# Decay rows as three bf16 parts, the old state scaled by GpSimd, and softmax groups whose last two key blocks are merged

**Profile.** The page is one execution under the profiler, slowest core; times in us unless marked ns, Lnnn a source line. Parts: engine busy times, 40 slices in busy tenths (PEclk is TensorE's granted clock), DMA queues, the critical chain, the costliest instruction groups (busy, mean ns, idle before and its releaser), DMA issues.

```text
span 1696.8 us, 31128 instructions; the slowest of 8 cores (1678.9 to 1696.8 us)
## 1 busy us (share of the span) xinstructions
PE 1575.8 (93%) x12293; PEld 1007.7 (59%) x12293; DVE 1114.1 (66%) x2283; ACT 1176.7 (69%) x2272; POOL 321.4 (19%) x470
## 2 busy tenths in 40 slices
PE   2979999999999998799899999998999999999998
PEld 1667777777777776344456555554555555655554
DVE  3878999898988885234332322315787776877775
ACT  4668897988889786566698999894554443644443
POOL 2423433344333243000210000201030000100000
PEclk9789998998999998899999999999999999999999
DMA  9620220111010033424370000305996222522221
GB/s 225 125 48 1 76 76 1 51 39 63 1 51 26 2 64 55 106 76 114 67 131 2 1 2 1 89 2 147 257 176 159 71 73 100 125 81 75 75 75 63
DMA packets 61110, 126.08 MB, mean 74 GB/s; under 512 B 19976, under 2 KB 32264, under 8 KB 58916
## 3 DMA queue, kind: packets, MB, share of 16 engines
q1 hardware_dynamic: 34436, 78.95, 15.0%
q0 software_dynamic: 26528, 45.14, 14.4%
HBM read 110.68 MB, written 34.60 MB: 86 GB/s over the span
## 4 chain that ended last, share of the span: by engine, by line
PE 60%; DVE 19%; ACT 13%; DMA 4%; POOL 3%; issue 2%; SPq 0%; ACTq 0%; POOLq 0%; DVEq 0%
PE ffps L72 24%; PE coreps L72 7%; PE pO L72 6%; DVE acc L84 5%; PE dfps L72 5%; PE slot L72 5%; PE wops L72 4%; PE projps L72 3%; DVE MR L80 3%; PE dfv L72 3%; DVE uacc L84 3%; ACT MR L111 2%; ACT E L111 2%; PE pOc L72 2%; ACT L111 1%
## 5 line engine op out<-in xcount | busy, mean ns | idle before, releaser
L111 ACT ACTIVATE uacc<-ffps,pp_s 128x384 f32<-128x384 f32 (+1 forms) x264 | 165.2, 635 | 241.8 <-PE ffps L72 206.2
L111 ACT ACTIVATE PT<-slot 128x1024 bf16<-128x1024 f32 (+1 forms) x320 | 279.9, 1007 | 16.9 <-PE slot L72 16.4
L84 DVE SCALAR_TENSOR_TENSOR uacc<-ffps,pp_s,uacc 128x384 f32<-128x384 f32 (+1 forms) x528 | 271.1, 569 | 19.5 <-ACT uacc L111 19.5
L72 PE MATMUL projps<-xnT,wbuf 128*128 128x512 bf16 x768 | 190.6, 394 | 1.7 <-ACT stg L111 0.8
L84 DVE SCALAR_TENSOR_TENSOR acc<-stg,pp_s,acc 128x512 f32<-128x512 f32 x240 | 187.9, 799 | 0.8
L111 ACT ACTIVATE MR<-coreps 128x256 fp32r<-128x256 f32 (+1 forms) x320 | 137.9, 447 | 48.2 <-PE coreps L72 25.4
L72 PE MATMUL coreps<-MR,L 128*128 128x256 f32 (+3 forms) x896 | 153.2, 295 | 11.9 <-ACT L L111 3.3
L72 PE MATMUL ffps<-Wd,act 128*128 128x512 bf16 x704 | 156.6, 384 | 3.1 <-DVE act L80 3.1
L72 PE MATMUL ffps<-hnT,wup 128*128 128x386 bf16 (+2 forms) x1056 | 156.0, 309 | 1.5 <-DVE uacc L84 1.5
L72 PE MATMUL pO<-Vd,PT 128*128 128x129 bf16 x1744 | 156.3, 224 | 0.7 <-DVE PT L80 0.5
L80 DVE TENSOR_TENSOR MR<-coreps,MR 128x256 fp32r<-128x256 f32 (+1 forms) x288 | 120.2, 432 | 37.7 <-PE coreps L72 31.4
(11 more groups left out here) (251 smaller groups left out, 2751.1 us busy)
## 6 DMA issues: line engine op xcount, KB each, us to landing
out<-ht SPq DMA_DIRECT2D x48, 512.0 KB, 3.3
ht<-out SPq DMA_DIRECT2D x32, 512.0 KB, 3.6
xt<-xl SPq DMA_DIRECT2D x24, 512.0 KB, 3.6
xs<-xnT SPq DMA_DIRECT2D x8, 1024.0 KB, 4.8
wbuf<-w_in POOLq DMA_DIRECT2D x56, 128.0 KB, 5.1
xr<-xl POOLq DMA_DIRECT2D x11, 512.0 KB, 6.9
Wd<-w_down POOLq DMA_DIRECT2D x22, 256.0 KB, 12.6
wup<-w_up POOLq DMA_DIRECT2D x16, 352.0 KB, 36.0
```

The costliest lines, as they stand in the source:

```text
L72: return self.on(self.engine.matmul(*a, **k), last)
L84: return self.on(self.engine.scalar_tensor_tensor(*a, **k), last)
L111: return self.on(self.engine.activation(*a, **k), last)
```

**Timings so far.**

| quantity | value |
|---|---|
| median of 3 runs | 1696.58 us |
| profiled execution, its own time | 1698.36 us |
| its span, slowest core | 1696.8 us |
| spans of the 8 cores | 1678.9 to 1696.8 us |
| PE / DVE / ACT / POOL busy | 93% / 66% / 69% / 19% |
| granted TensorE clock, mean of the two dies | 0.971 and 0.971 |

**Reference program.**

```python
def gated_delta_rule(q, k, v, g, beta):          # chunks of C steps, 4 heads of 128
    g = cumsum(g, axis=-1)                       # log decay inside a chunk
    decay = exp(where(tril, g[..., :, None] - g[..., None, :], -inf))
    k_beta = k * beta[..., None]
    lower = where(strict, einsum('bhnid,bhnjd->bhnij', k_beta, k) * decay, 0.0)
    rhs = concatenate([v * beta[..., None], k_beta * exp(g)[..., None]], axis=-1)
    sol = triangular_solve(eye + lower, rhs)     # value, k_cumdecay
    intra = where(tril, einsum('bhnid,bhnjd->bhnij', q, k) * decay, 0.0)
    q_dec = q * exp(g)[..., None]
    k_dec = k * exp(g_last[..., None] - g)[..., None]
    def step(state, inp):
        v_new = value_i - k_cumdecay_i @ state
        o = q_dec_i @ state + intra_i @ v_new
        state = state * exp(g_last_i) + k_dec_i.T @ v_new
        return state, o

def diff_attention(q, k, v, lam):                # causal, two softmax maps of 64 per head
    p = softmax(where(causal, q @ k.T * scale, -inf))
    return (p[:, :, 0] - lam * p[:, :, 1]) @ v

# layer: u = RMSNorm(h) @ W_in; oA = RMSNorm(gated_delta_rule(silu(conv4(u)))) * silu(z)
#        oB = diff_attention(rope(RMSNorm(u))); h += concat(oA, oB) @ W_out
#        h += W_down(silu(gate) * up), [gate, up] = conv3(RMSNorm(h) @ W_up)
```

**Modification.** DeltaNet. The cumulated log decay, which the mask of decays needs along rows, was made in each chunk by fp32 matmuls with g broadcast as weights. It is now made once for a tile of 512 (in `cs`, from six copies of g that GpSimd makes, step g6), split by VectorE into three bf16 parts (pa to pf), and spread in each chunk by one bf16 matmul for each head with a selecting column. The matmuls that spread exp(g) for q (eb) are gone: ScalarE takes the exp of the unmasked rows, and a second set of matmuls (mk) writes the masked ones into the same bank. The old state is multiplied by its decay by GpSimd (sd) and VectorE adds the new part in one operation. The durations and shifts of the scheduler are others. The convolution's taps stay on VectorE. First loads: x ahead of the constants, all w_in blocks issued one after the other, the small setup later. Softmax stage: the last two key blocks of a group share one slot, one exp and one mask; pO and pOc are copied to SBUF and normalised from there; the filler matmuls are gone; rms and turn come some pairs later, and the last turn is among the W_out steps.

```diff
     def pe_cs(tt):
-        P.wait_ge(*done("g", tt))
+        P.wait_ge(*done("g6", tt))
...
-        P.matmul(ps[:, 32:48], lhsT=trif, rhs=g16, start=True, stop=True)
-        P.matmul(ps[:, 48:64], lhsT=trif, rhs=g16, start=True, stop=False)
+        P.matmul(ps[:, 32:64].rearrange("p (s j) -> p s j", s=2), lhsT=trif, rhs=g16.unsqueeze(1).broadcast_to([128, 2, 16]), start=True, stop=False)
         P.matmul(ps[:, 48:64], lhsT=identf, rhs=l16, start=False, stop=True)
-        signal(P.matmul(ps[:, 64:80], lhsT=ntrif, rhs=g16, start=True, stop=True), "cs", tt)
+        signal(P.matmul(ps[0:96, 128:256], lhsT=g6[tt % 2][:, :], rhs=trif, start=True, stop=True), "cs", tt)
+
+    def row_of(c, h, side):
+
+        i = c % 4 * 4 + h
+        return side[:, i:i + 1].to_broadcast([96, 128])
...
     def pe_ro(c):
...
         P.matmul(ps[:, :], lhsT=identb, rhs=negL, start=True, stop=False)
         for h in range(4):
-            ins = P.matmul(ps[:, hs(h)], lhsT=g_of(c, h), rhs=ntrif, start=False, stop=(h == 3))
+            ins = P.matmul(ps[:, hs(h)], lhsT=row_of(c, h, rownsel), rhs=gparts[c // 4 % 2][:, :], start=False, stop=(h == 3))
...
     def pe_r2(c):
...
+        for h in range(4):
+            ins = P.matmul(ps[:, hs(h)], lhsT=row_of(c, h, rowsel), rhs=gparts[c // 4 % 2][:, :], start=True, stop=True)
+        signal(ins, "r2", c)
+
+    def pe_mk(c):
+        ps = core_bank("r2", c)
+        P.wait_ge(*done("eb", c))
         P.matmul(ps[:, :], lhsT=identb, rhs=negT, start=True, stop=False)
         for h in range(4):
-            ins = P.matmul(ps[:, hs(h)], lhsT=g_of(c, h), rhs=trif, start=False, stop=(h == 3))
-        signal(ins, "r2", c)
-
-    def pe_eb(c):
-        ps = core_bank("eb", c)
-        pe_bank_free("eb", c)
-        P.wait_ge(*done("sx", c // 4))
-        for h in range(4):
-            ins = P.matmul(ps[:, hs(h)], lhsT=scale(c, "upto", h).to_broadcast([128, 128]), rhs=identf, start=True, stop=True)
-        signal(ins, "eb", c)
+            ins = P.matmul(ps[:, hs(h)], lhsT=row_of(c, h, rowsel), rhs=gparts[c // 4 % 2][:, :], start=False, stop=(h == 3))
+        signal(ins, "mk", c)
...
+    def act_eb(c):
         A.wait_ge(*done("r2", c))
...
+        signal(A.activation(out=E2[OWNC.index(c) % 2][:], in_=core_bank("r2", c)[:, :], func=AF.Exp), "eb", c)
...
-        signal(V.tensor_tensor(out=qdT[OWNC.index(c) % 3][:], in0=chunk(qTt, c), in1=core_bank("eb", c)[:, :], op=ALU.mult), "qd", c)
+        signal(V.tensor_tensor(out=qdT[OWNC.index(c) % 3][:], in0=chunk(qTt, c), in1=E2[OWNC.index(c) % 2][:], op=ALU.mult), "qd", c)
...
     def dve_Su(c):
...
-            V.wait_ge(*done("Sb", c - 1))
-        for h in range(4):
-            ins = V.scalar_tensor_tensor(out=S32[:, hs(h)], in0=S32[:, hs(h)], scalar=scale(c, "all", h), in1=core_bank("S", c)[:, hs(h)], op0=ALU.mult, op1=ALU.add)
-        signal(ins, "Su", c)
+            V.wait_ge(*done("sd", c))
+        signal(V.tensor_tensor(out=S32[:], in0=core_bank("S", c)[:, :], in1=S32[:], op=ALU.add), "Su", c)
...
+    def pool_sd(c):
+        G.wait_ge(*done("Sb", c - 1))
+        G.wait_ge(*done("sx", c // 4))
+        signal(G.tensor_tensor(out=heads(S32[:]), in0=heads(S32[:]), in1=each(scale(c, "all", 0, 4)), op=ALU.mult), "sd", c)
...
     def dve_pa(tt):                      # and pb, pc, pd, pf: the three parts
+        signal(V.tensor_copy(out=gparts[tt % 2][:, :], in_=core_bank("cs", tt)[0:96, 128:256]), "pa", tt)
...
+        signal(V.tensor_tensor(out=mid, in0=core_bank("cs", tt)[32:64, 128:256], in1=mid, op=ALU.subtract), "pb", tt)
...
-    pairs = [(g, kb) for g in range(1, NG) for kb in range(groups[g][2] + 4)]
+    pairs = [(g, kb) for g in range(1, NG) for kb in range(groups[g][2] + 3)]
...
+    def score_parts(p):
+
+        g, kb = pairs[p]
+        if closing(p):
+            return [(256, kb, 256), (128, kb + 1, 384)]
+        return [(pair_off(p), kb, pair_off(p))]
...
     def dve_raw(g):
...
+        V.wait_ge(at_pe.sem, at_pe.at["O0", g_last[g]])
...
+        V.tensor_copy(out=raw[:, 0:387], in_=pO[:, 0:387]).then_inc(at_dve.sem, 1)
+        V.tensor_copy(out=raw[:, 387:774], in_=pO[:, 512:899]).then_inc(at_dve.sem, 1)
+        V.wait_ge(at_pe.sem, at_pe.at["O", g_last[g]])
+        V.tensor_copy(out=raw[:, 774:1032], in_=pOc[:, 0:258]).then_inc(at_dve.sem, 1)
...
-    def pe_fill(g):
-
-        if groups[g][2] >= 12 or g == 2:
-            if g == 4:
-                return
-            P.wait_ge(at_dve.sem, at_dve.at["mix", g - 1])
-        elif g > 1:
-            return
-        for _ in range(3):
-            P.matmul(tO[:, :], lhsT=identb, rhs=I4b, start=True, stop=True)
...
     def pool_program():
...
-        for w in "kv":
+        G.wait_ge(*x_loaded(2))
+        for w in "kvqz":
             for k in range(8):
                 pool_wdn(w, k)
...
     def sp_program():
         sp_load(0)
-        SP.dma_start(out=pp[:], in_=pp_d[:, :]).then_inc(pp_in, 16)
-        sp_load(1)
         SP.dma_start(out=w1r[:], in_=nw_d[0:1, :].partition_broadcast(128)).then_inc(w1_in, 16)
         SP.dma_start(out=identb, in_=cb_d[:, 0:128]).then_inc(ident_in, 16)
-        sp_load(2)
-        sp_load(3)
-        SP.dma_start(out=posr, in_=posr_d[:, :]).then_inc(pos_in, 16)
-        SP.dma_start(out=cb[:, 128:2304], in_=cb_d[:, 128:2304]).then_inc(const_in, 16)
+        for b in range(1, 4):
+            sp_load(b)
+        SP.dma_start(out=pp[:], in_=pp_d[:, :]).then_inc(pp_in, 16)
         SP.dma_start(out=cf[:], in_=cf_d[:, :]).then_inc(const_in, 16)
+        SP.dma_start(out=cb[:, 128:2336], in_=cb_d[:, 128:2336]).then_inc(const_in, 16)
         SP.dma_start(out=pval[:], in_=pval_d[:, :]).then_inc(const_in, 16)
```

More of the change, by code:

```diff
@@ L537, in build_program @@
     step(("hmu",), "pool", 300, at + 0.2, [("hrx",)])
-    for w, late in (("g", 16000), ("k", 26000), ("v", 36000), ("q", 60000), ("z", 70000)):
+    for w, late in (("g", 12000), ("k", 21500), ("v", 30000), ("q", 39000), ("z", 47000)):
         step(("wdn", w), "sp", 1, -20, late=late)
@@ L602, in build_program @@
         at = 4 * tt - 2.9
-        step(("cs", tt), "pe", 1300, at, [("g", tt), ("lb", tt)], banks=[("core", [("sx", tt), ("sy", tt)])])
+        step(("g6", tt), "pool", 300, at, [("g", tt), ("cs", tt - 2)])
+        step(("cs", tt), "pe", 1300, at, [("g6", tt), ("lb", tt)], banks=[("core", [("sx", tt), ("sy", tt), ("pb", tt), ("pc", tt)])])
+        rows_free = [(s_, c) for s_ in ("ro", "mk") for c in range(4 * tt - 8, 4 * tt - 4)]
+        step(("pa", tt), "dve", 200, at, [("sx", tt), ("sy", tt)] + rows_free)
+        step(("pb", tt), "dve", 200, at, [("pa", tt)])
+        step(("pc", tt), "dve", 200, at, [("pa", tt), ("pf", tt - 1)])
+        step(("pd", tt), "dve", 200, at, [("pc", tt)])
+        step(("pf", tt), "dve", 200, at, [("pd", tt)])
         step(("sx", tt), "act", 250, at, [("cs", tt)] + old, table="exp")
@@ L642, in build_program @@
             a = at + 0.8
[L643 to L646, removed]
+            step(("r2", c), "pe", 1150, a, [("pb", tt), ("pf", tt), ("sy", tt), ("in", own_before(c, 2))], banks=[("core", [("E2", c)])])
+            step(("eb", c), "act", 600, a + 0.1, [("r2", c), ("in", own_before(c, 2))], table="exp")
+            step(("qd", c), "dve", 690, a + 0.2, [("eb", c), ("O", own_before(c, 3))] + q_in)
+            step(("mk", c), "pe", 220, a + 0.2, [("eb", c)])
+            step(("E2", c), "act", 1200, a + 0.2, [("mk", c), ("qd", c), ("sy", tt)], table="exp")
             step(("qk", c), "pe", 400, a + 0.4, q_in + [("E2", c), ("O", own_before(c, 3))], banks=[("core", [("in", c)])])
@@ L842, in build_program, with closing, at_walk @@
     ends = {g_last[g]: g for g in range(1, NG)}
-    LAG_RMS, LAG_TURN = 4, 9
+    LAG_RMS, LAG_TURN = 7, 11
+    def closing(p):
+        g, kb = pairs[p]
+        return kb == groups[g][2] + 2
     def pair_off(p):
         g, kb = pairs[p]
-        return max(0, (kb - groups[g][2]) * 128)
+        return max(0, min(1, kb - groups[g][2]) * 128)
+    LAST_G = NG - 1
     HALO_AT = g_last[3] + 1 + 12
-    def at_walk(halo_score, halo_exp, score, halo_value, value, fill, halo_den, halo_rec, halo_ms, rms, turn):
+    def at_walk(halo_score, halo_exp, score, halo_value, value, halo_den, halo_rec, halo_ms, rms, turn):
         score(0)
@@ L859, in at_walk @@
             if 1 <= t <= NP:
[L860 to L865, removed]
+                value(t - 1)
             if o in (0, 1, 3, 4, 6, 7, 9, 10):
@@ L892, in dve_at_walk @@
     def dve_at_walk(halo_mask, halo_raw, halo_o, halo_mix, mask, raw, osum, ssq, nrm, mix):
-        for t in range(NP + 12):
+        for t in range(NP + 13):
             o = t - HALO_AT
@@ L906, in dve_at_walk @@
                 raw(ends[t - 2])
+            if t - 9 in ends:
+                nrm(ends[t - 9])
+            if t - 2 in ends:
                 osum(ends[t - 2])
@@ L923, in slot, with value_parts @@
         return SLOT[p % 2]
+    def score_parts(p):
+        g, kb = pairs[p]
```

(107 more changed lines are left out.)

143 lines of the change are left out of this document (66 added, 77 removed), and 18 rows, old and new, of the table SPEED.

**Predicted.** The prediction took TensorE, then VectorE, to bound the DeltaNet stage and ScalarE the softmax stage. Gains of 25 us there, 4 at the start and 6 in softmax were summed to about 36, so 1659 us, range 1640 to 1681.

**After the run.** Change in run time: +0.84%.

The changed kernel takes 1712.62 us (median of 5 runs, 1705.17 to 1879.75) against 1697.0 us before in the same runs: 1.0084 times the time before, 95% interval 1.0056 to 1.0112. It is slower by some 14 us, where 1659 us was forecast.

What follows compares the result with a forecast made beforehand.

Steps and rivals of the forecast that it cites:

- Work taken off TensorE shortens the stage: DeltaNet stage: net 40 to 45 us off TensorE shortens it until VectorE binds; 500 us become about 475, minus 25.
- VectorE 4 us less: DeltaNet stage: VectorE loses four state operations a chunk (31.2 us), gains one (19 us) and small ones (about 8 us).
- moving the decay to GpSimd: DeltaNet stage: the state's decay on GpSimd, busy 37%, was to run beside the solve.
- The five small operations for each tile: DeltaNet stage: five small VectorE operations added for each of eight tiles, forecast at about 8 us.
- Engines that close don't interleave beyond some 94%: DeltaNet stage: with TensorE at about 437 of 500 us and VectorE about 443, 500 us become about 475.
- second mask: DeltaNet stage: counted among the work put on TensorE in place of the removed fp32 passes; no separate size given.
- The strongest way to the other side: DeltaNet stage: VectorE waits on GpSimd's decay and the split rows, stage keeps its length; 1700 us with nothing from softmax.
- The start: First 40 us, TensorE busy 10 behind a DMA share of 0.99: x ahead of the constants gains 4 us.
- Softmax: Softmax stage, paced by ScalarE: merged exps save 2.6 us, waits at group ends and filler give back some; minus 6.

**Why the prediction was wrong.**

It said 1659 us, faster by 2.2%; the kernel is slower by 0.84%. The DeltaNet stage (projection, convolution, recurrence) grew by some 38 us where 29 us of gain were forecast with the start; the softmax stage shrank by 23.6 us. Point by point:

- **"Work taken off TensorE shortens the stage": this step failed, and it carried 25 of the forecast's 36 us.** It was read from TensorE's 94.8 busy us in 100. The amount was right: the two-pass fp32 matmuls for the decay rows and for the scale of q were 71.5 us on core 7, and 31.6 us stand in their place. But it brought no time. With these matmuls made one-pass bf16 in the kernel before, and nothing else changed but three small operations a tile, TensorE was busy 562 us instead of 590 and the time stayed at 0.9999 of before (0.9986 to 1.0012). A queue that runs in order can be full and still not set the pace alone, as the chain of waits of the kernel before showed, from 150 to 640 us (share of the stretch by engine and line; the line is cut by the view):

```profile
by line: PE coreps L72 17.4%; DVE acc L84 13.7%; PE projps L72 8.2%; DVE MR L80 8.1%; ACT E L111 5.8%; ACT MR L111 5.7%; ACT L111 3.9%; ACT L L111 3.7%; ACT xnT L111 3.2%; ACT xn L109 2.8%; issue 2.7%; DVE acc L88 2.6%; DVE xn L84 2.2%; DVE
```

  TensorE's two large lines have 26% of it. Summed over all lines, the three engines share this chain about evenly: on the eight cores VectorE has 30 to 36%, ScalarE 28 to 33%, TensorE 26 to 33%. The prediction used busy shares only. In the changed kernel TensorE's busy time did not even fall (587 us): its granted clock went from 0.95 to 0.89, and the 512 matmuls of 128x256 that the change doesn't touch took 333 ns instead of 316.

- **The main cause of the slower time is VectorE in the DeltaNet stage, held up by GpSimd.** VectorE's operations are stretched beside GpSimd's by 51 to 52 us in all, instead of 21 to 24, and VectorE is busy 583 us instead of 557. The chain of waits of the changed kernel, over the same stretch, shows what that did:

```profile
by line: DVE acc L84 23.4%; PE coreps L72 16.5%; DVE MR L80 9.5%; PE projps L72 5.0%; DVE acc L88 4.9%; ACT E L111 4.3%; DVE Xb L84 4.0%; DVE vtok L80 2.8%; ACT MR L111 2.8%; issue 2.5%; DVE S L80 2.1%; DVE L L80 1.9%; ACT L111 1.8%; PE pro
```

  The taps went from 13.7 to 23.4%, and all of VectorE from 30 to 36% to 56 to 63%. With GpSimd's four large two-input operations reading one tensor only, the stretching fell to 17 us, VectorE's share of the chain to 30 to 39%, and the ratio from 1.0084 to 0.997: 19 us, about half of the 38 (in the profiled executions the stage ended 24 us earlier). The same replacement in the kernel before (stretching 23 to 11 us) showed no gain: 1695.5 and 1697.1 us against 1695.78.

- **The rest of the loss stays open.** With GpSimd's operations on one tensor the stage still ended some 16 us later than before, 7 of them ahead of the first chunk's state and 9 in the chunks. ScalarE is one candidate: it is busy 24 us more in the stage, with 12 further table loads of 1.28 us and 10.2 us for the exp of 16 chunks. In the kernel with bf16 rows 26.3 us of copies on ScalarE, placed inside the chain, cost 19 us. Against it, the changed kernel with GpSimd's operations on one tensor, 10 fewer table loads and another order was no faster than without these last two (0.9993 against 0.997). The longer chain of the new steps, their order and the lower clock were not parted from it.

- **"VectorE 4 us less": wrong in sign.** The four state operations a chunk did become one, some 35 us to 21.7. But moving the decay to GpSimd was counted as free because GpSimd was busy 37%. With the decay back on VectorE and GpSimd's step empty, the ratio was 1.0105 (1.0083 to 1.0127) and VectorE's busy time the same 585 us: what the move saved, it lost in stretching, 14 us. Two further terms were missed. The product for q now has both inputs in SBUF, and its 16 operations take 1028 ns instead of 684, 5 us more. The five small operations for each tile are 13 us, not 8. The Trainium skill, "SBUF — State Buffer", section "Who interferes with whom", says that a VectorE instruction with two inputs in SBUF contends with a GpSimd instruction that reads SBUF, and that the port pair which the two share is an exclusive lock. By that rule the trace agrees for two-input operations (two taps of 0.74 us took 2.31, and the product for q grew when its input left PSUM), and for operations with one input from PSUM, 417 ns before and 415 after. GpSimd operations with one input contend by it as well; measured, 17 of the 52 us of stretching were left with them.

- **"Engines that close don't interleave beyond some 94%".** No run shows this limit; it turned TensorE's freed 40 us into 25 us of time. Putting 35 us of matmuls back into the changed kernel cost 18 us there: TensorE's work had a price when it was added, and none was paid back when it was removed from the old order. The sum itself has slips that change nothing: its terms of 25, 4 and 6 us make 35 and so 1662 us, VectorE's work from 120 to 620 us is 451.5 us and not 448, and there is no second mask (48 mask matmuls before and after).

- **The strongest way to the other side** that the forecast named, VectorE waiting on GpSimd's decay and on the split rows, with 1700 us and nothing from softmax, had the right engines, but not the mechanism: in the changed kernel VectorE waits most for TensorE's results (34.8 us from 150 to 640 us), and it is the running operations that get longer, not the waits for the decay. That its 1700 us lies near 1712.62 is luck: the stage did not keep its length but grew by 38 us, and the softmax stage gained 23.6.

- **The start: 4 us of gain were forecast and 5 us lost.** TensorE is busy 5.2 us in the first 40, instead of 10.0. x and its norm weights came earlier (first transposes at 11.0 us instead of 14.6), but the first w_in blocks are issued behind x, at 14.7 us instead of 2.7, and TensorE waits 14.3 us for them until 40.2 us. The first chunk's state comes 4.8 us later on core 7, 1.5 to 5.3 on the eight cores. No run puts the loads back alone.

- **Softmax: minus 6 forecast, minus 23.6 measured.** The direction was right. The exps of ScalarE fell by 5.1 us (286.7 to 281.6) where 2.6 were forecast. Missed was a wait that the trace before showed, ScalarE idle 13.9 us ahead of the rms operations of the groups; the waits for the scores (slot) fell too, from 16.8 to 11.3 us. These three terms, 5.1, 13.9 and 5.5 us, make 24.5. They are an account of ScalarE's time on core 7; no run changed one of them alone.

Without the softmax part the kernel would have been slower by some 2%, by an estimate from the 14 us lost in all and the 23.6 gained there.

**What to carry to other kernels.**

Before counting on work taken off the busiest engine, read the chain of waits of that stage. In the kernel before three engines shared it about evenly, and relieving one gave nothing back: with 28 us off TensorE the time stayed at 0.9999 of before, and no gain was seen with 12 us of stretching off VectorE. Adding did cost: 26 us of copies in ScalarE's chain took 19 us. In the changed kernel VectorE had over half of the chain, and there taking 34 us of its stretching away gave 19 us. An idle GpSimd is no free place for a two-input operation when VectorE's own operations read SBUF: price it with VectorE's time for the overlap. An operand moved from PSUM to SBUF has the same price (the product for q). And look for idle time in front of small operations of the pacing engine: here 13.9 us of it stood ahead of 16 operations of 0.2 us, and was gone when they came three steps later.

**What the runs showed of the hardware.**

- VectorE's operations with their inputs in SBUF stretch beside GpSimd's two-input operations: a tap of 740 ns had a longest time of 1651 ns, and one of 474 ns took 1.39 us. The product for q took 684 ns with one input in PSUM and 1028 ns with both in SBUF. With GpSimd's operations on one input the taps' mean fell from 869 to 770 ns, while GpSimd's own four operations took 1.5 to 1.8 us instead of 1.1 to 1.4.
- TensorE's granted clock was lower where TensorE was idle more: in the DeltaNet stage it was a mean of 0.95 of the 2.4 GHz level with 590 busy us in 665, and 0.89 with 587 in 703, though 284 fewer matmuls were done. So busy time was the same for less work. With matmuls added to the changed kernel the clock rose from 0.91 to 0.94 (100 to 640 us, core 7), and busy time grew by 13 us for 35 us of them. A busy share compares work only at the same clock.
